# Rotary and copy products of a two-block transformer kernel replaced by DMA moves, with a new VectorE order at several places

### What does this kernel compute?

```python
# rotary embedding, as both blocks use it: a half turn with a sign, then cosine and sine
def rope(x, positions):
    ...
    x1, x2 = x[..., : d // 2], x[..., d // 2:]
    return jnp.concatenate([x1 * cos - x2 * sin, x2 * cos + x1 * sin], axis=-1)

# first block, DEPTH = 2, 256 tokens, D_MODEL = 1024
for l in range(DEPTH):
    h = rms_norm(x, norm_mix[l])
    x = x + (swa_sb_mixer(h, ...) if l % 2 == 0 else hgrn2_mixer(h, ...))
    x = x + memory_cross_attention(rms_norm(x, norm_cross[l]), mem_n, ...)
    x = x + conv_ffn(rms_norm(x, norm_ffn[l]), ...)

# second block: pool mixer and swiglu, then sparse attention (16 heads, 4 groups) and 8 experts
for i in range(DEPTH):
    h = pool_mixer(x, ...) if i % N_MIXERS == 0 else nsa_mixer(x, ...)
    x = layer_norm(ALPHA * x + h, ln_g[i, 0], ln_b[i, 0])
    f = swiglu(x, ...) if i % 2 == 0 else moe_ffn(x, ...)
    x = layer_norm(ALPHA * x + f, ln_g[i, 1], ln_b[i, 1])

# in nsa_mixer: q, ks and kw are turned by rope_2; kc and vc are made from blocks of 32 tokens
kc = compress(kv(kc_raw), pe_k, w1_k, w2_k)   # silu(blk @ w1) @ w2
out = gates * (compressed, selected, sliding-window attention)
return out @ w_out
```

### What does the change do?

Half turns of the rotary are done by GpSimd-issued DMAs that move quarters of 32 partitions; the sign that the `rot` matrix held goes into the sine tile (`signed`). The copies for the sliding keys and for the compression are DMAs too; the compression's columns are then gathered by eight VectorE copies in place of four. At slot 7 of the cross-attention and hg_in phases, and at the ends of the feed-forward phases, VectorE's order of low-part splits and other work changes; in the mixer's rounds `keep` stands ahead of `weigh`; in the experts the gathering and the adding of outputs move by a slot. The sparse attention's output is announced to TensorE group by group. Context lines are cut.

```diff
@@ -148,6 +148,8 @@
         rope_tmp = over("rope_tmp", "alo", 4 * BLK)
+        rope_far = over("rope_far", "alo", 10 * BLK, skip=4 * BLK)
+        rope_far_last = over("rope_far_last", "ahi", 2 * BLK)
@@ -383,7 +384,8 @@
         ROPED = (0, 2, 4, 6, 12, 16)
-        ROPE_BANK = (3, 4, 5, 6, 3, 4)
+        ROPE_FAR = [rope_far[:, 2 * n * BLK:2 * (n + 1) * BLK] for n in range(5)] + [rope_far_last[:, :]]
+        ROPE_SIGN = 452
@@ -607,11 +609,37 @@
-            for n, b0 in enumerate((12, 16)):
-                pool.wait_ge(nsa_roped, 5 + n)
+            def turned(to, src, done):
+                for quarter in range(4):
+                    there, here = slice(32 * quarter, 32 * quarter + 32), slice(32 * (quarter ^ 1), 32 * (quarter ^ 1) + 32)
+                    pool.dma_start(to[there, :], src[here, :]).then_inc(done, 16)
+            def swapped(to, src, done):
...
                     there, here = slice(64 * half, 64 * half + 64), slice(64 - 64 * half, 128 - 64 * half)
-                    pool.dma_start(W(28 + 2 * n, 2)[there, :], W(b0, 2)[here, :]).then_inc(keys_swapped, 16)
+                    pool.dma_start(to[there, :], src[here, :]).then_inc(done, 16)
+            pool.wait_ge(rope_in, 1)
+            turned(W(18, 5), W(0, 5), rope_turned[0])
+            pool.wait_ge(heads_ready, 1)
+            for g in range(2):
+                for half in range(2):
+                    pool.dma_start(W(35 + g)[64 * half:64 * half + 64, :], W(4)[64 * g:64 * g + 64, :]).then_inc(keys_copied, 16)
+            e_nsa = PHASES["nsa_in"].e
+            pool.wait_ge(banks_drained, e_nsa + 2)
+            swapped(W(28, 4), W(8, 4), cmp_swapped)
+            for n in range(6):
+                pool.wait_ge(banks_drained, e_nsa + n + 3)
+                if n >= 2:
+                    pool.wait_ge(nsa_roped, n - 1)
+                turned(ROPE_FAR[n], W(ROPED[n], 2), rope_turned[n % 2])
+                if n == 5:
+                    pool.wait_ge(nsa_roped, 5)
+                    swapped(W(28, 2), W(12, 2), keys_swapped)
+            pool.wait_ge(nsa_roped, 6)
+            swapped(W(30, 2), W(16, 2), keys_swapped)
@@ -1553,16 +1581,8 @@
                 for tt in range(2):
-                    turn(ps[:, 5, BLK + tt * P:BLK + (tt + 1) * P], W(5)[:, tt * P:(tt + 1) * P])
-                for b in range(5):
-                    last = mm(ps[:, 3 + b // 2, (b % 2) * 256:(b % 2 + 1) * 256], C("rot"), W(b), start=True, stop=True)
-                last.then_inc(rope_rot, 1)
-            def swa_key_copies():
-                pe.wait_ge(heads_ready, 1)
-                for g in range(2):
-                    last = mm(ps[:, 3, g * 256:(g + 1) * 256], C(f"dup{g}"), W(4), start=True, stop=True)
-                last.then_inc(dup_ready, 1)
+                    last = turn(ps[:, 5, BLK + tt * P:BLK + (tt + 1) * P], W(5)[:, tt * P:(tt + 1) * P])
+                last.then_inc(half_turned, 1)
@@ -1605,8 +1625,6 @@
                     swa_sums()
-                if s == 7:
-                    swa_key_copies()
@@ -1615,7 +1633,7 @@
             proj_pe("ab_in", None, skip=2, then={2: token_rstd, **{s: lambda s=s: after_ab_slot(s) for s in range(3, 9)}})
-            pe.wait_ge(dup_copied, 1)
+            pe.wait_ge(keys_copied, 64)
@@ -1657,7 +1675,7 @@
-            proj_pe("hg_in", 7, then={1: lambda: (folded_norm_pe(5), hg_rstd_columns()),
+            proj_pe("hg_in", 7, then={1: lambda: folded_norm_pe(5), 2: hg_rstd_columns,
@@ -1722,28 +1740,9 @@
-            def group_copies():
-                pe.wait_ge(banks_drained, e_nsa + 2)
-                for br in range(2):
-                    for g in range(4):
-                        last = mm(ps[:, 3 + g // 2 + 2 * br, (g % 2) * 256:(g % 2 + 1) * 256], C(f"dup{g % 2}"),
-                                  W(8 + 2 * br + g // 2), start=True, stop=True)
-                last.then_inc(cmp_dup, 1)
-            def half_turn(n, p):
-                pe.wait_ge(banks_drained, e_nsa + p + 1)
-                if n >= 4:
-                    pe.wait_ge(nsa_roped, n - 3)
-                for b in range(2):
-                    last = mm(ps[:, ROPE_BANK[n], b * 256:(b + 1) * 256], C("rot"), W(ROPED[n] + b), start=True, stop=True)
-                last.then_inc(rope_rot, 1)
...
                 pe.wait_ge(cmp_cols, 1)
-                half_turn(0, 2)
@@ -1754,20 +1753,17 @@
-                half_turn(2, 4)
...
-                half_turn(3, 5)
...
-                half_turn(4, 6)
@@ -1780,14 +1776,13 @@
-                half_turn(5, 7)
...
             hi_first_slot(PHASES["nsa_in"], 1, 15)
-            proj_pe("nsa_in", None, skip=1, then={1: branch_gates, 2: group_copies, 3: hidden_layers, 4: lambda: half_turn(1, 3),
+            proj_pe("nsa_in", None, skip=1, then={1: branch_gates, 3: hidden_layers,
@@ -1938,19 +1933,19 @@
                             few_turn(e, q)
-                        if part == 0 and e and s in (2, 5):
-                            if s == 2:
+                        if part == 0 and e and s in (1, 5):
+                            if s == 1:
...
                             few_spread(e - 1, s // 4, 5)
-                        if part == 1 and e % 2 and e < EXPERTS - 1 and s in (0, 2):
+                        if part == 1 and e % 2 and e < EXPERTS - 1 and s in (0, 3):
...
                                 pe.wait_ge(gather_kept, e + 2)
-                            few_gather((e + 1) // 2, s // 2, 5)
+                            few_gather((e + 1) // 2, s // 3, 5)
@@ -2262,6 +2257,9 @@
                             dve.wait_ge(pv_done, u + 1)
                             evacuate(o_blocks(g), qt * P, banks(o_bank(kind, o)))
+                            if qt == 1:
+                                dve.wait_ge(o_drained, o + 1)
+                                V.memset(small[:, 639:640], 0.0).then_inc(h_ready, 1)
@@ -2290,7 +2288,7 @@
                         for s in range(ph.n):
-                            if conv or i < 3 or s < ph.n - 1:
+                            if i < 3 or s < ph.n - 1:
@@ -2342,6 +2340,8 @@
                                            op1=ALU.add).then_inc(acc_drained, 1)
+                    if conv and after is None and c == 0:
+                        split_lo(ph.g + ph.n - 1 + AHEAD)
@@ -2412,6 +2413,8 @@
                     if s == 10:
                         maxima("xa", u0 + 1, 0, r3(banks(xa_bank(1)), 4))
+                    if s == 7:
+                        scale_heads((0, 1), 16, "xa_q", 42, 2).then_inc(heads_ready, 1)
@@ -2421,8 +2424,6 @@
                     if s == 6:
                         scale_heads(range(4), 0, "xa_k", 46, 1)
-                    if s == 7:
-                        scale_heads((0, 1), 16, "xa_q", 42, 2).then_inc(heads_ready, 1)
@@ -2451,11 +2452,6 @@
-            def attention_whole(outputs):
-                dve.wait_ge(o_drained, outputs)
-                V.memset(small[:, 639:640], 0.0).then_inc(h_ready, QUARTERS)
@@ -2490,6 +2486,7 @@
             V.tensor_copy(ident_r[:, :], C("ident")).then_inc(ident_ready, 1)
+            step(V.tensor_reduce(small[:, ROPE_SIGN:ROPE_SIGN + 1], C("rot"), AX, ALU.add))
@@ -2531,17 +2528,19 @@
                 step(V.tensor_copy(small[:, AB_RSTD:AB_RSTD + 2], ps[:, 7, 256:258]))
+            def signed(sine):
+                link(V.tensor_scalar(sine, sine, small[:, ROPE_SIGN:ROPE_SIGN + 1], -1.0, ALU.mult, ALU.mult))
...
             def swa_rope():
                 dve.wait_ge(rope_in, 1)
+                dve.wait_ge(sines_ready, 1)
                 sync()
-                dve.wait_ge(rope_rot, 1)
-                dve.wait_ge(sines_ready, 1)
-                rope(W(0, 5), banks(3, 3)[:, 0:5 * BLK], 5, W(34), W(33), W(28, 5)).then_inc(heads_ready, 1)
+                signed(W(33))
+                dve.wait_ge(rope_turned[0], 64)
+                rope(W(0, 5), W(18, 5), 5, W(34), W(33), W(28, 5)).then_inc(heads_ready, 1)
+                dve.wait_ge(half_turned, 1)
                 step(V.tensor_copy(W(37), ps[:, 5, BLK:2 * BLK]))
-            def swa_keys_copied():
-                dve.wait_ge(dup_ready, 1)
-                V.tensor_copy(W(35, 2), ps[:, 3, :]).then_inc(dup_copied, 1)
@@ -2557,8 +2556,6 @@
             def after_ab_drain(s):
-                if s == 8:
-                    swa_keys_copied()
@@ -2661,11 +2658,13 @@
             for s in range(hg.n):
+                if s == 7:
+                    drain(hg, s, lambda bank, s: times_rstd(HG_OUT[s], bank))
...
                     dve.wait_ge(rstd_ready, 5)
                     drain(hg, 0, lambda bank, s: times_rstd(HG_OUT[s], bank))
-                if 1 <= s < 8:
+                if 1 <= s < 7:
@@ -2674,13 +2673,13 @@
                 if s == 5:
                     scan_decays()
-                if 7 <= s <= 14:
-                    weigh(s - 6)
...
                 if s >= 8:
                     keep(s - 8)
+                if 7 <= s <= 14:
+                    weigh(s - 6)
@@ -2789,20 +2788,22 @@
```

(35 more changed lines are left out.)

### What did one profiled run look like?

The page is one execution under the profiler, slowest core; times in us unless marked ns, Lnnn a source line. Parts: engine busy times, 40 slices in busy tenths (PEclk is TensorE's granted clock), DMA queues, the critical chain, the costliest instruction groups (busy, mean ns, idle before and its releaser), DMA issues.

```text
span 2309.4 us, 35619 instructions
## 1 busy us (share of the span) xinstructions
PE 2265.2 (98%) x14695; PEld 2040.6 (88%) x14695; DVE 1890.1 (82%) x2055; ACT 1322.3 (57%) x1322; POOL 2.4 (0%) x8
## 2 busy tenths in 40 slices
PE   9999999999999999999999999999999999999998
PEld 9799999989989999999997888888888888888886
DVE  7896997787868968655667788998898989898997
ACT  6544433555444434533436567767777777767775
POOL 0000000000000000000000000000000000000000
PEclk9999999999999999999999999999999999999999
DMA  6343555432434554555340489999999999999997
GB/s 265 110 166 130 180 183 183 174 137 110 170 131 175 183 183 146 214 179 184 131 138 1 168 325 374 359 342 366 365 373 351 355 357 377 356 344 354 373 360 273
DMA packets 169552, 556.75 MB, mean 241 GB/s; under 512 B 8752, under 2 KB 8880, under 8 KB 133168
## 3 DMA queue, kind: packets, MB, share of 16 engines
q1 hardware_dynamic: 168048, 547.44, 65.1%
q10 hardware_dynamic: 1152, 6.50, 0.7%
q0 software_dynamic: 192, 0.52, 0.1%
HBM read 552.86 MB, written 1.05 MB: 240 GB/s over the span
## 4 chain that ended last, share of the span: by engine, by line
PE 70%; DVE 5%; ACT 2%; issue 1%; DMA 1%; ACTq 0%; DVEq 0%; SPq 0%
PE ps L1164 13%; PE ps L1162 13%; PE ps L1163 13%; PE ps L1156 8%; PE ps L1158 8%; PE ps L1157 8%; PE ps L1369 2%; ACT whi L640 1%; DVE wlo L2030 1%; PE ps L1847 1%; PE ps L1651 1%; DMA raw<-stream 1%; PE ps L1391 0%; DVE work L2649 0%; PE ps L1427 0%
## 5 line engine op out<-in xcount | busy, mean ns | idle before, releaser
L2030 DVE TENSOR_TENSOR wlo<-raw,whi 128x2048 fp32r<-128x2048 f32 x513 | 1171.2, 2288 | 230.4 <-ACT whi L640 174.8
L640 ACT ACTIVATE whi<-raw 128x2048 fp32r<-128x2048 f32 x513 | 982.4, 1916 | 529.5 <-PE ps L1158 288.6
L1156 PE MATMUL ps<-hh,whi 128*128 128x256 f32 x1888 | 538.6, 285 | 6.4 <-DVE hl L2142 1.9
L1157 PE MATMUL ps<-hl,whi 128*128 128x256 f32 x1888 | 534.2, 283 | 0.0
L1158 PE MATMUL ps<-hh,wlo 128*128 128x256 f32 x1888 | 534.2, 283 | 0.0
L1162 PE MATMUL ps<-whi,hh 128*128 128x512 f32 x960 | 384.2, 400 | 0.0
L1164 PE MATMUL ps<-wlo,hh 128*128 128x512 f32 x960 | 376.6, 392 | 0.0
L1163 PE MATMUL ps<-whi,hl 128*128 128x512 f32 x960 | 375.3, 391 | 0.0
L1156 PEld LDWEIGHTS ps<-hh,whi 128*128 128x128 f32 x1888 | 362.2, 192 | 9.1 <-issue 7.3
L1157 PEld LDWEIGHTS ps<-hl,whi 128*128 128x128 f32 x1888 | 362.3, 192 | 0.3
L1158 PEld LDWEIGHTS ps<-hh,wlo 128*128 128x128 f32 x1888 | 362.2, 192 | 0.0
(11 more groups left out here) (387 smaller groups left out, 2569.2 us busy)
## 6 DMA issues: line engine op xcount, KB each, us to landing
raw<-stream SPq DMA_DIRECT2D x519, 1024.0 KB, 5.4
work<-w_in ACTq DMA_DIRECT2D x1, 2240.0 KB, 10.3
stage<-stage_consts ACTq DMA_DIRECT2D x4, 512.0 KB, 3.7
work<-mem_in ACTq DMA_DIRECT2D x2, 1024.0 KB, 5.3
x<-x_in SPq DMA_DIRECT2D x1, 1024.0 KB, 5.1
out<-x SPq DMA_DIRECT2D x4, 256.0 KB, 2.3
const<-consts SPq DMA_DIRECT2D x1, 548.5 KB, 11.9
work<-work POOLq DMA_DIRECT2D x4, 128.0 KB, 3.0
```

Of the source, the lines that this page charges most:

```text
L640: nc.scalar.activation(whi[hi_at(g, odd)][:, :], raw[g % RAWS][:, :], ACT.Copy).then_inc(hi_ready, 1)
L1156: mm(out_ap, hi_w, hi_x, start=start, stop=False, **kw)
L1157: mm(out_ap, hi_w, lo_x, start=False, stop=False, **kw)
L2030: V.tensor_tensor(wlo[g % RAWS][:, :], raw[g % RAWS][:, :], whi[hi_at(g, odd)][:, :].bitcast(F32), ALU.subtract).then_inc(lo_ready[g % RAW ...
```

### How fast was the old version?

| what | value |
|---|---|
| median of three runs | 2315.61 us |
| profiled execution's own time | 2311.34 us |
| span of the profile | 2309.4 us, 35619 instructions |
| TensorE matmul busy | 2265.2 us, 98% |
| VectorE busy | 1890.1 us, 82% |
| ScalarE busy | 1322.3 us, 57% |
| GpSimd busy | 2.4 us, 8 instructions |
| DMA, second half of the span | 340 to 377 GB/s in nearly all slices |
| TensorE's wait at the sparse output (L1156) for VectorE L2457 | 1.3 us |
| TensorE's wait for the copied sliding keys (L1387 for L2544) | 1.2 us |
| TensorE's wait at hg_in (L1634) for ScalarE L658 | 1.0 us |
| TensorE's wait in the experts at L1847 for VectorE L2985 | 1.7 us, 3 times |
| TensorE's wait in the experts at L1912 for VectorE L3036 | 0.8 us, 2 times |

### What was predicted before the run?

TensorE, busy for 98% of the span, was taken as the bound. Products 13.2 us plus waits 6.3 us less stalls 1.5 us gave 18.0 us off 2315.6, so 2298 us, with 2289 to 2309 us eight times in ten.

### Did it help?

Change in run time: -1.2%.

The changed kernel took 2287.25 us (median of 4 runs, 2283.18 to 2289.89) against 2314.31 us for the kernel before on the same chip. The ratio is 0.9882, with a 95% interval of 0.9865 to 0.9900. The span of the profile went from 2309.4 to 2281.4 us.

A forecast was written before the change was run, and what follows sets the result against it.

The forecast's parts named there:

- The waits, counted at half: TensorE's waits that the new order aims at: 12.6 us together, half counted, 6.3 us, as some will only move.
- nearly neutral: Putting the keeping ahead of the weighing: nearly no gain or loss if the next scores need both.
- The experts' waits, read from the matmul rows: Waits of 1.7 and 0.8 us in the experts, listed within the 12.6 us of which half was counted.
- The products, 13.2 us counted in full: Four groups of 54 removed TensorE products: 6.2, 3.6, 2.3 and 1.1 us busy, no idle before them, 13.2 us gained.
- 1.5 us for stalls that still reach TensorE: Allowance of 1.5 us lost to late moves, above all at the last key swap.
- One listed wait of 1.2 us, counted with the new order: One of the smaller TensorE waits in the 12.6 us the new order aims at, counted at half.
- The other side, 2328 us: Moves queue behind 1 MB weight tiles at six half turns and two key copies: up to 30 us lost; slower 0.06.
- 5 us had been estimated: Four moves of a half turn, issued by GpSimd about half a microsecond apiece, take 5 us.
- VectorE's slack: Sparse projection: VectorE is busy some two thirds, so a late landing would mostly eat its slack.
- The gain survives into the experts: Work taken off early starts the experts early; the weight stream is near full rate, but TensorE hardly waits, so gain stays.

### Why was the prediction right in direction and too small?

The main cause of the 27.1 us is two gains of nearly the same size: TensorE lost 54 products (the DMA moves alone took 10.7 us off), and most of TensorE's waits for VectorE went (the new order alone took 12.1 us off). The second was forecast at 6.3 us, half of the waits that the matmul rows show. That is the step that failed: by the lengths of the stages 14.8 us went, 8.8 outside the experts and 6.0 in them.

- **The waits, counted at half: wrong.** The forecast listed 12.6 us of waits and counted 6.3 us, because "some will only move". No wait of that size turned up elsewhere. Outside the experts the listed waits that the order aims at were 2.6, 2.5, 1.5, 1.3 and 1.0 us, 8.9 us together. With the order changed only there, the first two fell to 0.9 us each and the others went, 7.1 us by the matmul rows, and the stages up to the norm behind the sparse attention became 8.8 us shorter. That this is nearly the 8.9 us of the list is chance: part of the waits stayed, and those that went were longer than the matmul rows show (8.4 us by the weight loads). The forecast called it nearly neutral to put the keeping ahead of the weighing in the second mixer's rounds; with both that and the reordered cross attention, their stage shrank by 3.2 us, and the scores' waits for the keeping from 2.6 to 0.9 us. The share of each wasn't taken apart.
- **The experts' waits, read from the matmul rows: the term that was mis-sized most.** 2.5 us were listed and about 1.25 us counted. The weight loads of the same trace had 7.2 us for the same two causes. With the experts' order changed alone, the experts took 922.53 in place of 928.16 us and the kernel 7.4 us less; with only that put back, the changed kernel lost about 10 us.
- **The products, 13.2 us counted in full: the idea right, the size a little high.** Busy time of a group of products includes the tail of the last. One half turn, two products of two passes each, is in the stretch from L1766 to L1777, 6.93 us before (1181.99 to 1188.92) and 6.07 us after (1164.00 to 1170.07): 0.86 us less. Six of them make 5.2 us, where their group held 6.2 us of busy time. At the same 0.215 us for one pass, the 54 that went (27 products of two passes) are worth 11.6 us by my estimate.
- **1.5 us for stalls that still reach TensorE: right in place, high in size.** The only new wait on a move was 0.8 us, at the last swap of the key halves, ahead of the first scores of the sparse attention. A new one of 0.5 us for VectorE (L2547) stands in the first mixer. Five of the sparse attention's six half turns had landed before VectorE asked; the first cost VectorE 1.24 us, which didn't reach TensorE. This is the timeline of VectorE at the first three half turns of the changed kernel:

```profile
1141.28 0.69 DVE L2458 TENSOR_TENSOR rope_tmp<-rope_far,stage 128x512 f32<-128x512 f32 x1 [1.24 <-DMA rope_far<-work]
...
1152.86 0.68 DVE L2458 TENSOR_TENSOR rope_tmp<-rope_far,stage 128x512 f32<-128x512 f32 x1
...
1158.61 0.68 DVE L2458 TENSOR_TENSOR rope_tmp<-rope_far,stage 128x512 f32<-128x512 f32 x1
```

- **One listed wait of 1.2 us, counted with the new order: in the wrong term.** TensorE waited there for VectorE to copy the sliding keys. With the new order alone it is still 1.2 us; with the moves alone it is gone, as VectorE no longer makes the copy.
- **The other side, 2328 us by moves that land 3 to 4 us late each time: didn't happen.** A single move of the first five half turns landed 3.5 to 5.4 us after its issue. The first half turn, issued from 1134.57 us on, was there at 1141.28 us, 6.7 us later where 5 us had been estimated, but VectorE's slack took the difference, as the forecast had expected.
- **The gain survives into the experts: true for the change, not for the moves alone.** With the moves and the old order of the experts, the weight loads' waits for the adding grew from 4.2 to 6.0 us and the stage by 2.9 us. So the two halves taken alone, 10.7 and 12.1 us, make less than the whole. With the moves alone, two of the seven waits are the long ones (1.65 and 1.68 us, the others 0.5 to 0.6 us). What lengthened them wasn't tried and stays open, and the intervals of the two halves would also allow that part of the difference is noise.

Put together from what the runs showed: 11.6 us of products, less 0.8 us at the key swap, 8.8 us of waits outside the experts and 6.0 us in them make 25.6 us, of 27.1 measured. The 1.2 us wait for the copied sliding keys brings the sum to 26.8 us. What the new splits at the ends of the feed-forward phases are worth wasn't isolated; the stage ahead of the sparse projection, which holds two of these ends, took 1.0 us more, with up to 1.7 us of it the low clock.

### What carries over to other kernels?

When TensorE is busy for 98% of the span, as here, count its waits at their full time, and read them from the weight-load rows as well as from the matmul rows: a wait of 0.5 us, repeated with each of seven experts, stood in the matmul rows only twice, as the modelled end of the matmul before it covers the rest. When VectorE has slack behind the wait, asking for the result one slot later (or making it one slot earlier) gains most of it: 6.0 of 7.2 us in the experts. Products that only move data were better done by DMA here, where the result isn't needed for a slot's time, about 6 us; count them by the time between their starts (0.215 us a pass here), not by the busy time of their group (0.26 us a pass for the half turns).

### What did the runs show of the hardware?

TensorE's granted clock fell to its low level, 1.2 of 2.4 GHz, for some 3 us at a time, in places for 7 to 14 us, and not at the same places in each run. In the kernel before, one such stretch lies in the sparse projection:

```profile
1188.92 3.75 PE L1777 MATMUL ps<-small,work 64*128 64x15 f32 x64
...
1193.67 0.63 PE L1162 MATMUL ps<-whi,hh 128*128 128x512 f32 x1
1194.10 0.63 PE L1163 MATMUL ps<-whi,hl 128*128 128x512 f32 x1
...
1197.05 0.40 PE L1162 MATMUL ps<-whi,hh 128*128 128x512 f32 x1
1197.28 0.40 PE L1163 MATMUL ps<-whi,hl 128*128 128x512 f32 x1
```

In the low stretch (granted clock 0.51 from 1193 to 1196 us) these products start 0.43 us apart, behind it 0.23 us. By its busy share TensorE had no gap in the 10 us before, but what it ran last were 64 products of only 15 columns each. The other low stretches of the eight profiles also begin behind products of mostly 1 to 48 columns or behind idle gaps of 1.3 us and more. A busy share of 100% didn't keep the clock up here. The changed kernel's first profile has the same narrow products in that stage and no low stretch, and its second has two (3.4 us lost at most), with the same code.

Over a whole profile the low clock can have cost 8.7 us (before, and the changed kernel) to 17.4 us (the new order alone, and the experts' order alone); 2.3 to 3.9 us of that stand at the end, where TensorE has little left to do. This is as large as some of the effects here, so single spans must not be compared without it: the new order alone had a span of 2301.5 us and the moves alone 2301.2 us, though their low-clock shares were 17.4 and 11.0 us. The page "TensorE: Matmul & The Clock Gate" of the Trainium skill (Part 1: The HAM clock gate) says that the number of slow matmuls at a kernel's start differs between runs of the same kernel. What the two profiles of the changed kernel show is a difference within the kernel, 8.7 and 12.4 us; the first products of the eight profiles start within 0.02 us of one another.

GpSimd's moves within the core's memory took about 0.5 us each to issue (1.97 us for four) and 4.2 us to land for 64 KB, with the weight stream running beside them. A smaller move wasn't faster than the 128 KB one of before (3.0 us). In the changed kernel the last four 128 KB moves took 2.3 to 5.0 us.
